# A gated DeltaNet stage: the inversion rounds as 64x64 products on two quarters of TensorE, a one-transpose decay row, and the state chain's links over the whole step

## The chip, the cores and the metric

The kernel runs on the 8 cores of one Trainium2 chip, as one program on each core; the cores are two dies of four. The metric is the device time of the slowest core, in microseconds (us). Each core has TensorE (PE), VectorE (DVE), ScalarE (ACT), GpSimd (POOL) and SyncE (SP), which issues DMAs. Each engine works through its own instructions in order and waits on semaphores for the others. A float32 product is two passes over the array here, and each pass is one weight load (PEld) and one matmul record (PE) in the trace; a transpose of float32 data, and a product of float32r data, is one. The kernel splits float32 weights and activations into a high and a low float32r part and makes three such products of them.

## The reference

One layer of a hybrid decoder, for 1024 tokens of width 1024. Of its parts only the DeltaNet branch bears on the change. Per head (8 heads of width 128) it takes q, k and v from a projection and a causal convolution with four taps, normalizes q and k, and then works in chunks of 64 tokens:

```python
    n = -jnp.einsum('bhncd,bhnsd->bhncs', kb, k) * dec_strict
    t = unit_lower_inverse(n)
...
def unit_lower_inverse(n):
    t = jnp.eye(C, dtype=n.dtype) + n
    p = n
    for _ in range(int(math.log2(C)) - 1):
        p = p @ p
        t = t + t @ p
    return t
...
        v_new = u_n - jnp.einsum('bhcd,bhde->bhce', w_n, state)
        o_n = jnp.einsum('bhcd,bhde->bhce', qd_n, state) + jnp.einsum('bhcs,bhse->bhce', qk_n, v_new)
        state = gt_n[..., None, None] * state + jnp.einsum('bhcd,bhce->bhde', kd_n, v_new)
```

So each chunk has a matrix n that is strictly lower triangular, of which powers are taken by squaring; and the state is carried from chunk to chunk. After this branch come the windowed attention, the merge, the cross-attention and the feed-forward layer, which the change does not touch.

## The kernel before

The kernel takes chunks of 128 tokens, 8 to a head (numbered c = 0 to 7), each as two blocks of 64 with a correction for the quarter between them. `deltanet` (line 642) runs 8 steps, g = 0 to 7, one for each head. A step does three things side by side:

- It prepares head g: the products of k with itself, the decays, the matrix n, and its inverse in six rounds, r = 0 to 5 (the loop at line 862 on PE).
- It runs the state chain of head g-1 (so step 0 has none, and the chain of head 7 runs in the next stage, with other banks). The chain is 22 links in a fixed order, `LINKS` (line 487): of each chunk, `r` (state times the keys, then DVE L608), `v` (times the inverse, then ACT L588) and `s` (the state's update, then DVE L616). Each link is one float32 product on PE, two records, and one operation on DVE or ACT that the next link waits for. The last two chunks are the core's own ones, and their links also add to the output (L555, L566, L575). `pe_link`, `dve_link` and `act_link` emit link i on each engine.
- It projects the input for head g+1: 40 pieces of three float32r products each (L232, L233, L234), which the order of PE spreads over 18 places, `share()`, by the list `CUTS`; ACT copies the results out (`copy_proj`), DVE makes the convolutions (L995 and three times L998 for each of k, v and q), and ACT applies silu (L948). In step 7 there is no head 8, and pieces of the attention's value projection (L253 to L255) stand in those places, by `EARLY_CUTS`.

The order of work is written out by hand for each engine, in `pe_step`, `act_step`, `dve_step` and `pool_step`. On PE a step begins with transposes of k (L816) and q (L819), a share, the products of k with itself (L825, 16 records, into both halves of bank pair DA), another share of six pieces, the products of q and k (L831), the transposes of the decay row (L837), and the decay row of q (L839 and L842, six records), for which DVE has to have made `rowA` and `rowQ` (semaphore `rows_done`, set by L1120). Then come a share, the transposes of v (L849) and of n (L854), a share, and the rounds.

A round r is, on PE: for j = 0 and 1 (four chunks each) four products of 128x128 (L880 for r = 0, L882 for 1 to 4, L885 for 5), each followed by a link; a share; four transposes (L895) of the new powers; a link; a share; and a link. The stationary operand of a product is `p_full`, 128 by 128 with the power of each block on its diagonal and zeros in the other two quarters; the moving one is `pd`, the power and the sum of the inverse side by side, 64 columns each. ACT copies each result's power back (L1070), DVE adds the rest to the sum (L1176), and after the transposes ACT (L1076, j = 0) and DVE (L959, j = 1) put the blocks back into `p_full`; the next round waits for `p_full_done`. Round 5 is followed by small transposes (L904) and 64x64 products (L909, L919) for the quarter between the blocks, and by the copies of the inverse into `nT` (ACT L1099, L1100; DVE L1196). Links stand at slots `4 * r + i`, that is, all 22 from round 0 to the first half of round 5's. The links' products go to the second half of DA, and their output to the second half of DB. At the end of a step ACT copies the projection of q (L932), then the diagonal of the inverse (L1099, L1100), and applies silu to q; DVE makes the convolutions of q and of v, and with the next step the sums of squares (L1108), a copy (L1110), and the rows.

## Time and profile before

| | |
|---|---|
| Time before, median of 3 runs | 907.25 us (906.83 to 907.86) |
| Profiled execution, its own time | 915.45 us |
| Its span on the slowest core | 914.4 us (the other cores 907.9 to 914.2) |
| PE busy | 872.2 us, 95% of the span |
| DVE, ACT, POOL busy | 621.6 (68%), 506.6 (55%), 49.5 us (5%) |
| DeltaNet steps 0 to 7 | from some 52 us to 490 us of the span |
| One of the steps 1 to 6 | 54.4 to 55.0 us |
| Granted TensorE clock, steps 0 to 6 | 1.00 |

The busy time of PE counts each matmul from its start to a modelled end, and the matmuls overlap; so a stretch can show PE at 99% where it waited for a few tenths of a microsecond here and there. The start of a matmul record and the start of the next give the pace. The time of the profiled execution is 8.2 us above the median of the unprofiled ones.

### The profile page before, as it was taken

What the parts mean: (1) busy time and instruction counts of PE and PEld (TensorE: products, weight loads), DVE (VectorE), ACT (ScalarE), POOL (GpSimd) and SP (SyncE); (2) the same over time, 40 slices, a digit from 0 to 9 for tenths busy, and PEclk for the clock granted to TensorE, in tenths of its full rate; (3) what the DMA queues carried; (4) which work ended last, traced back from release to release, by engine and by line L of the source; (5) the groups of instructions that cost most, each with busy time, mean ns of one, the idle gap of its engine ahead of it and who ended that gap; (6) DMA issues with size and microseconds to landing.
All of it is one profiled execution on the core that took longest, in us unless ns stands there. A gap on an engine that the chain in (4) does not pass through costs nothing.

```text
span 914.4 us, 16164 instructions; the slowest of 8 cores (907.9 to 914.4 us)
## 1 busy us (share of the span) xinstructions
PE 872.2 (95%) x5072; PEld 744.5 (81%) x5072; DVE 621.6 (68%) x981; ACT 506.6 (55%) x912; POOL 49.5 (5%) x63
## 2 busy tenths in 40 slices
PE   5999999999999999999799999999999999799996
PEld 4887888888888888888687889886887998588885
DVE  4456675856768576675746656759957954778877
ACT  5254555546455554555534275548775764657564
POOL 1020020201102020020200000000000000000000
PEclk9999999999999999999999999999999889988888
DMA  8410101100010010002112258537769995599990
GB/s 260 148 29 19 48 24 27 44 24 25 24 48 24 24 47 22 27 24 65 53 31 85 92 150 248 176 125 231 230 199 302 331 332 193 161 285 323 325 326 30
DMA packets 34113, 118.47 MB, mean 130 GB/s; under 512 B 4208, under 2 KB 5616, under 8 KB 34032
## 3 DMA queue, kind: packets, MB, share of 16 engines
q1 hardware_dynamic: 33024, 113.78, 39.1%
q0 software_dynamic: 1008, 3.67, 1.4%
q8 instruction: 44, 0.72, 0.3%
q14 instruction: 37, 0.30, 0.1%
HBM read 116.91 MB, written 0.52 MB: 128 GB/s over the span
## 4 chain that ended last, share of the span: by engine, by line
PE 90%; DVE 4%; issue 2%; ACT 2%; DMA 1%; DVEq 0%; ACTq 0%; SPq 0%
PE PP L232 7%; PE PP L234 7%; PE PP L233 7%; PE PP L253 6%; PE PP L255 6%; PE PP L254 6%; PE DA L882 4%; PE DB L882 3%; PE ai_p L234 2%; PE ai_p L232 2%; PE ai_p L233 2%; PE DC L895 2%; PE DA L562 2%; PE SC L253 2%; PE ai_p L253 2%
## 5 line engine op out<-in xcount | busy, mean ns | idle before, releaser
L227 DVE TENSOR_TENSOR wlo<-raw,whi 128x1024 fp32r<-128x1024 f32 x114 | 140.0, 1248 | 54.2 <-ACT whi L222 53.1
L222 ACT ACTIVATE whi<-raw 128x1024 fp32r<-128x1024 f32 x114 | 117.7, 1053 | 21.6 <-DMA raw<-in_weights 17.1
L232 PE MATMUL PP<-xh,whi 128*128 128x512 f32 (+2 forms) x320 | 126.5, 395 | 0.7 <-ACTq L1233 0.7
L234 PE MATMUL PP<-xh,wlo 128*128 128x512 f32 (+2 forms) x320 | 116.5, 364 | 0.0
L233 PE MATMUL PP<-xl,whi 128*128 128x512 f32 (+2 forms) x320 | 116.1, 363 | 0.0
L253 PE MATMUL PP<-whi,xh 128*128 128x512 f32 x166 | 72.0, 434 | 2.6 <-DVE wlo L227 1.4
L234 PEld LDWEIGHTS PP<-xh,wlo 128*128 128x128 f32 x320 | 61.2, 191 | 9.8
L255 PE MATMUL PP<-whi,xl 128*128 128x512 f32 x166 | 68.6, 413 | 0.0
L254 PE MATMUL PP<-wlo,xh 128*128 128x512 f32 x166 | 68.6, 413 | 0.0
L232 PEld LDWEIGHTS PP<-xh,whi 128*128 128x128 f32 x320 | 61.8, 193 | 7.3 <-issue 0.8
L233 PEld LDWEIGHTS PP<-xl,whi 128*128 128x128 f32 x320 | 61.7, 193 | 6.0
L1076 ACT ACTIVATE dn_p_full<-DC 64x256 f32<-64x256 f32 x80 | 30.2, 378 | 39.1 <-PE DC L895 38.5
L227 DVE TENSOR_TENSOR xl<-raw,xh 128x1024 fp32r<-128x1024 f32 x38 | 45.1, 1221 | 6.2 <-ACT xh L222 5.1
L253 PEld LDWEIGHTS PP<-whi,xh 128*128 128x128 f32 x166 | 33.9, 204 | 10.5 <-issue 4.6
L253 PE MATMUL PP<-xh 128*128 128x512 f32 x90 | 40.4, 449 | 2.0 <-DVE xl L227 1.2
L222 ACT ACTIVATE xh<-raw 128x1024 fp32r<-128x1024 f32 x38 | 38.7, 1050 | 5.9 <-PE PP L255 2.8
L1070 ACT ACTIVATE dn_pd<-DA 128x256 f32<-128x256 f32 x40 | 15.3, 384 | 47.6 <-PE DA L880 24.1
L255 PEld LDWEIGHTS PP<-whi,xl 128*128 128x128 f32 x166 | 33.7, 203 | 7.4
L959 DVE COPY dn_p_full<-DC 64x256 f32<-64x256 f32 x80 | 34.1, 427 | 7.8 <-PE DC L895 6.6
L254 PEld LDWEIGHTS PP<-wlo,xh 128*128 128x128 f32 x166 | 34.0, 205 | 6.1 <-issue 0.2
L882 PE MATMUL DA<-dn_pd,dn_p_full 128*128 128x128 f32 x256 | 36.0, 283 | 3.0 <-ACT dn_p_full L1076 2.1
L616 DVE SCALAR_TENSOR_TENSOR K<-K,gtot_e,DA 128x128 f32<-128x128 f32 x42 | 14.6, 348 | 34.5 <-PE DA L567 34.5
(413 smaller groups left out, 2084.5 us busy)
## 6 DMA issues: line engine op xcount, KB each, us to landing
raw<-in_weights SPq DMA_DIRECT2D x153, 512.0 KB, 5.4
pr<-in_weights SPq DMA_DIRECT2D x20, 512.0 KB, 7.1
oa<-in_weights SPq DMA_DIRECT2D x10, 512.0 KB, 7.4
qT<-in_weights SPq DMA_DIRECT2D x10, 512.0 KB, 7.3
ga<-in_weights SPq DMA_DIRECT2D x10, 512.0 KB, 6.7
xn<-in_x_frame SPq DMA_DIRECT2D x8, 512.0 KB, 11.8
turned_p<-in_ln_g POOLq DMA_DIRECT2D x3, 512.0 KB, 6.6
turned_p<-in_ln_b POOLq DMA_DIRECT2D x3, 512.0 KB, 7.8
```

The costliest lines, as they stand in the source:

```text
L222: act.activation(split_part(k, u, 0), tiles(k.raw[raw_slot(u)]), ACT.Copy).then_inc(k.w_rounded, 1)
L227: dve.tensor_tensor(split_part(k, u, 1), tiles(k.raw[raw_slot(u)]), split_part(k, u, 0).bitcast(F32), ALU.subtract).then_inc(k.w_split, 1)
L232: pe.matmul(out, w_hi, x_hi, start=first, stop=False)
L233: pe.matmul(out, w_hi, x_lo, start=False, stop=False)
L234: return pe.matmul(out, w_lo, x_hi, start=False, stop=last)
L253: pe.matmul(out, h, hi[:, c, :], start=first and i == 0, stop=False)
L254: pe.matmul(out, h, lo[:, c, :], start=False, stop=False)
L255: done = pe.matmul(out, l, hi[:, c, :], start=False, stop=last and i == 1)
L562: pe.matmul(bank.v, ch(s.nT[b], c), s.rbuf[:, :] if c else ch(s.vb[b], 0), start=True, stop=True).then_inc(s.v_done, 1)
L882: last = pe.matmul(tiles(out, CHUNK), p_full[:, c, :], pd[:, :, i, j, :], start=True, stop=True)
L959: last = copy(diag(p_full, e, j), turned[:, :, BLOCKS[e]])
L1076: spread_p(lambda out, src: act.activation(out, src, ACT.Copy), 0, blocks=(j,))
```

## The change

1. The products of the rounds. `p_full` [128, 8, 128] becomes `p_blocks` [128, 8, 64], without the zero quarters. Each product of 128x128 becomes two of 64x64, block 0 on partitions 0 to 63 and block 1 on 64 to 127, that is on opposite quarters of the array, one after the other, into the same bank. The moving operand leaves out the columns that are zero in round r: the first 2 ** r of each of its 64-column halves (none for r = 0). The memory clears of `p_full` and `no` go.
2. The decay row of q. DVE adds the own positions' decay into `rowQ` itself, from a table `own_gam` that is made once ahead of the steps; PE then needs one transpose in place of three float32 products.
3. The state chain. Its 22 links stand at slots 0 to 7 in the front of the step (`FRONT = 8`), and 8 to 21 in the rounds, three to a round, none in round 5. The first ones of head g's chain on DVE (1 and 2) stand in the convolution of v at the end of step g. The products of k with itself and the transposed n now use the first half of DA and the second half of DB (`NN`), so that the second half of DA is the chain's alone; they moved behind the decay rows. Shares are cut more finely in the front (two of six pieces become four of three); the rounds keep theirs.
4. Order. On DVE taps 2 and 3 of the convolution of k move into round 0. On ACT the copies of the inverse's diagonal stand ahead of the copy of q's projection.

```diff
-        p_full = sb("dn_p_full", [P, TT, P])
+        p_blocks = sb("dn_p_blocks", [P, TT, CHUNK])
...
-        QROW = slice(HALF, HALF + P)
+        QROW = slice(2 * P, 3 * P)
+
+
+        NN = (DA[:, 0:HALF], DB[:, HALF:2 * HALF])
...
-        CUTS = (0, 3, 6, 12, 18, 24, 25, 26, 27, 28, 29, 30, 31, 32, 33, 36, 37, 38, PIECES)
+        CUTS = (0, 3, 6, 9, 12, 15, 18, 24, 25, 26, 27, 28, 29, 30, 31, 32, 33, 36, 37, 38, PIECES)
...
+        FRONT = 8
+
+        def zeros(r):
+
+
+            return 2 ** r if r else 0
+
         def slot(r, i):
-
-            return 4 * r + i
+            return FRONT + 3 * r + i if r < 5 else len(LINKS)
...
             after(pe, k.chain.t_done, 2 * g)
+            pe_link(k, pe, chain_bank, g - 1, 0)
             after(pe, k.chain.o_copied, g - 1)
...
             pe.transpose(DA[:, 0:P], qT[:, :], k.ident[:, :]).then_inc(s.turned, 1)
+            pe_link(k, pe, chain_bank, g - 1, 1)
             share()
-
-            pe.wait_ge(s.squared, 2 * g + 2)
-            after(pe, k.chain.s_done, UPDATES * (g - 1))
-            for c in range(TT):
-                last = pe.matmul(ch(DA, c), ch(kT[b], c), ch(kT[b], c), start=True, stop=True)
-            last.then_inc(s.kk_done, 1)
+            pe_link(k, pe, chain_bank, g - 1, 2)
             share()
+            pe_link(k, pe, chain_bank, g - 1, 3)
+            share()
...
             for c in range(TT):
                 last = pe.transpose(ch(DC, c), rowA[:, c:c + 1].broadcast_to([P, P]), k.ident[:, :])
             last.then_inc(s.an_rows, 1)
-            pe.matmul(DB[:, QROW], rowQ[:, 0:1].broadcast_to([P, P]), k.ident[:, :], start=True, stop=False)
             for c in range(OWN_CHUNKS):
-                t = FIRST_OWN_CHUNK + c
-                last = pe.matmul(DB[:, QROW], k.gam[:, g, t:t + 1].broadcast_to([P, P]), k.own_place[:, c, :],
-                                 start=False, stop=c == OWN_CHUNKS - 1)
-            last.then_inc(s.aq_rows, 1)
+                last = pe.matmul(ch(DB, c), ch(kT[b], FIRST_OWN_CHUNK + c), qT[:, :], start=True, stop=True)
+            last.then_inc(s.qk_done, 1)
+            pe.transpose(DB[:, QROW], rowQ[:, 0:1].broadcast_to([P, P]), k.ident[:, :]).then_inc(s.aq_rows, 1)
+            pe_link(k, pe, chain_bank, g - 1, 4)
+            pe.wait_ge(s.squared, 2 * g + 2)
+            for c in range(TT):
+                last = pe.matmul(ch(NN[c // 4], c % 4), ch(kT[b], c), ch(kT[b], c), start=True, stop=True)
+            last.then_inc(s.kk_done, 1)
+            pe_link(k, pe, chain_bank, g - 1, 5)
+            share()
+            pe_link(k, pe, chain_bank, g - 1, 6)
             share()
...
                     for i in range(4):
-                        c = 4 * j + i
-                        out = DD[j][:, i * P:(i + 1) * P]
-                        if r == 0:
-                            last = pe.matmul(out[:, 0:CHUNK], p_full[:, c, :], pd[:, 0, i, j, :], start=True, stop=True)
-                        elif r < 5:
-                            last = pe.matmul(tiles(out, CHUNK), p_full[:, c, :], pd[:, :, i, j, :], start=True,
-                                             stop=True)
-                        else:
-                            last = pe.matmul(out[:, CHUNK:P], p_full[:, c, :], pd[:, 1, i, j, :], start=True, stop=True)
+                        for b2 in BLOCKS:
+                            turned_p = p_blocks[b2, 4 * j + i, :]
+                            out = DD[j][b2, i * P:(i + 1) * P]
+                            if r == 0:
+                                last = pe.matmul(out[:, 0:CHUNK], turned_p, pd[b2, 0, i, j, :], start=True, stop=True)
+                            elif r < 5:
+                                last = pe.matmul(tiles(out, CHUNK)[:, :, zeros(r):], turned_p, pd[b2, :, i, j, zeros(r):],
+                                                 start=True, stop=True)
+                            else:
+                                last = pe.matmul(out[:, CHUNK + zeros(r):P], turned_p, pd[b2, 1, i, j, zeros(r):],
+                                                 start=True, stop=True)
                     last.then_inc(s.dd_done, 1)
                     pe_link(k, pe, chain_bank, g - 1, slot(r, j))
...
                 pe_link(k, pe, chain_bank, g - 1, slot(r, 2))
                 share()
-                pe_link(k, pe, chain_bank, g - 1, slot(r, 3))
...
             act_chain_end(k, act, chain_bank, g - 1)
-            copy_proj(act, h, Q, 0)
             for j in range(2):
...
                 act.activation(diag(tiles(nT[b][:, :]), 1, j), half(1, j, 1), ACT.Copy).then_inc(k.chain.t_diagonal, 1)
+            copy_proj(act, h, Q, 0)
             silu(act, h, Q)
...
             dve.tensor_tensor(kde[:, :], colB[:, :], k.gtot[:, g, :], ALU.add).then_inc(s.rows_done, 1)
+            dve_link(k, dve, chain_bank, g - 1, 4)
...
+            dve_link(k, dve, chain_bank, g - 1, 5)
...
             conv(dve, h, Q)
-            conv(dve, h, V)
+            conv(dve, h, V, (0, 1))
+            if h < HEADS:
+                dve_link(k, dve, chain_bank, g, 1)
+            conv(dve, h, V, (2,))
+            if h < HEADS:
+                dve_link(k, dve, chain_bank, g, 2)
+            conv(dve, h, V, (3,))
```

On ACT, links 0, 3 and 6 stand at the head of the step, behind the logarithm (L1026) and behind the exponential of `x2` (L1051). On DVE link 7 stands behind the product with `beta` (L1152).

## Rows read from the trace of the kernel before

**Rows 1.** The page: the chain that ended last, and one group (busy, mean ns).

```profile
PE 90%; DVE 4%; issue 2%; ACT 2%; DMA 1%; DVEq 0%; ACTq 0%; SPq 0%
L616 DVE SCALAR_TENSOR_TENSOR K<-K,gtot_e,DA 128x128 f32<-128x128 f32 x42 | 14.6, 348 | 34.5 <-PE DA L567 34.5
```

**Rows 2.** Windows: steps 2 and 7; length, busy us (x instructions) per engine, clock, DMA.

```profile
156.10:210.50 54.40, 54.24 (x390) 47.67 (x389) 37.22 (x75) 29.53 (x71) 5.04 (x4) 1.00 0.10 30
429.20:485.90 56.70, 49.82 (x349) 42.45 (x347) 36.82 (x74) 26.56 (x66) 5.44 (x4) 0.97 0.17 50
```

**Rows 3.** Groups by line and form, 60 to 480 us: busy us, mean ns, idle before.

```profile
L882 PE MATMUL DA<-dn_pd,dn_p_full 128*128 128x128 f32 x256 | 36.0, 283 | 3.0 <-ACT dn_p_full L1076 2.1 <-issue 0.9
...
L880 PE MATMUL DB<-dn_pd,dn_p_full 128*128 128x64 f32 x64 | 8.2, 270 | 0.1
```

**Rows 4.** Timeline of rounds 3 and 4 of step 1: start us, length us, instructions merged.

```profile
142.51 0.97 PEld L882 LDWEIGHTS DA<-dn_pd,dn_p_full 128*128 128x128 f32 x8
142.54 1.13 PE L882 MATMUL DA<-dn_pd,dn_p_full 128*128 128x128 f32 x8
...
143.76 1.13 PE L882 MATMUL DB<-dn_pd,dn_p_full 128*128 128x128 f32 x8
...
145.66 0.60 PE L895 MATMUL DC<-ident,dn_pd 128*128 128x128 f32 x4
...
147.47 1.13 PE L882 MATMUL DA<-dn_pd,dn_p_full 128*128 128x128 f32 x8
```

**Rows 5.** Timeline of step 0, which has no links: transposes, then the next round.

```profile
83.21 0.63 PE L895 MATMUL DC<-ident,dn_pd 128*128 128x128 f32 x4
...
85.06 0.57 PE L882 MATMUL DA<-dn_pd,dn_p_full 128*128 128x128 f32 x3 [0.53 <-ACT dn_p_full L1076]
```

**Rows 6.** Timeline of the 64x64 work at the end of step 1.

```profile
155.30 0.28 PE L234 MATMUL PP<-xh,wlo 128*128 128x260 f32 x1
...
155.51 0.41 PE L904 MATMUL DA<-ident,dn_pd 64*64 64x64 f32 x4
...
156.08 0.68 PE L909 MATMUL DC<-dn_pd,dn_no 64*64 64x64 f32 x16
...
157.67 0.22 PE L919 MATMUL DB<-dn_x,dn_d 64*64 64x64 f32 x1
...
157.69 0.22 PE L919 MATMUL DA<-dn_x,dn_d 64*64 64x64 f32 x1
...
158.02 0.22 PE L919 MATMUL DB<-dn_x,dn_d 64*64 64x64 f32 x1
...
158.17 0.39 PE L232 MATMUL PP<-xh,whi 128*128 128x260 f32 x1
```

**Rows 7.** One line, L1756 (cross-attention, float32): duration ns min/median/max, forms.

```profile
L1756 PE MATMUL SC<-K,qT x24: 483/486/592, 619.8 to 659.7; 128*128 128x384 f32 x16, 128*128 128x512 f32 x8
```

**Rows 8.** Timeline of ACT at the end of step 1.

```profile
153.14 1.28 ACT L948 ACT_TABLE_LOAD   x1
154.44 1.06 ACT L948 ACTIVATE kT<-kT 128x1024 f32<-128x1024 f32 x1
...
156.02 0.38 ACT L1092 ACTIVATE dn_d<-DA 64x256 f32<-64x256 f32 x1 [0.36 <-PE DA L904]
```

**Rows 9.** Timeline from the end of step 1 to the rows of step 2.

```profile
159.32 0.39 ACT L932 ACTIVATE dn_xq<-PP 128x260 f32<-128x260 f32 x1 [1.49 <-PE PP L234]
159.60 0.40 ACT L1099 ACTIVATE K<-dn_pd 64x256 f32<-64x256 f32 x1
...
162.24 4.06 DVE L998 SCALAR_TENSOR_TENSOR dn_vT<-xpad,cw,dn_vT 128x1024 f32<-128x1024 f32 x3
...
164.25 1.95 PE L825 MATMUL DA<-kT 128*128 128x128 f32 x16
...
169.76 0.17 DVE L1120 TENSOR_TENSOR dn_kde<-dn_colB,gtot 128x8 f32<-128x8 f32 x1
...
170.22 0.61 PE L831 MATMUL DB<-dn_qT,kT 128*128 128x128 f32 x4
```

More of the change, by code:

```diff
@@ L668, in deltanet @@
         rowQ = sb("dn_rowQ", [P, 1])
+        own_gam = sb("dn_own_gam", [P, HEADS])
         colB = sb("dn_colB", [P, TT])
@@ L819, in pe_step @@
             pe.transpose(DA[:, 0:P], qT[:, :], k.ident[:, :]).then_inc(s.turned, 1)
+            pe_link(k, pe, chain_bank, g - 1, 1)
             share()
-            pe.wait_ge(s.squared, 2 * g + 2)
-            after(pe, k.chain.s_done, UPDATES * (g - 1))
-            for c in range(TT):
-                last = pe.matmul(ch(DA, c), ch(kT[b], c), ch(kT[b], c), start=True, stop=True)
-            last.then_inc(s.kk_done, 1)
+            pe_link(k, pe, chain_bank, g - 1, 2)
+            share()
+            pe_link(k, pe, chain_bank, g - 1, 3)
             share()
             pe.wait_ge(s.kn_copied, g + 1)
-            for c in range(OWN_CHUNKS):
-                last = pe.matmul(ch(DB, c), ch(kT[b], FIRST_OWN_CHUNK + c), qT[:, :], start=True, stop=True)
-            last.then_inc(s.qk_done, 1)
             pe.wait_ge(s.rows_done, g + 1)
@@ L1132, in dve_step @@
             dve.wait_ge(s.aq_exp, g + 1)
-            after(dve, k.chain.o_done, g - 1)
             for c in range(OWN_CHUNKS):
@@ L1175, in dve_step @@
                         dve.wait_ge(s.dT_added, 10 * g + 2 * (r - 2) + j + 1)
[L1176 to L1177 removed]
+                    d = half(1, j)[:, :, zeros(r):]
+                    dve.tensor_tensor(d, tiles(DD[j][:, 0:HALF])[:, :, CHUNK + zeros(r):P], d, ALU.add).then_inc(s.dT_added, 1)
                 if r == 5:
                     continue
[L1180 to L1184 removed]
+                dve.wait_ge(s.p_turned, 5 * g + r + 1)
+                spread_p(dve.tensor_copy, 1)
+                dve_link(k, dve, chain_bank, g - 1, slot(r, 2))
+                if r == 0:
+                    conv(dve, h, K, (3,))
                 if r == 2:
@@ L1225, in _ @@
             pe.wait_ge(k.set_up.gam_read, 2)
+            pe.wait_ge(k.set_up.small_loaded, 16 * k.set_up.SMALL)
+            for c in range(OWN_CHUNKS):
+                last = pe.matmul(DC[:, 0:HEADS], k.own_place[:, c, :], k.gam[:, :, FIRST_OWN_CHUNK + c],
+                                 start=c == 0, stop=c == OWN_CHUNKS - 1)
+            last.then_inc(s.own_gam_done, 1)
             for g in range(HEADS):
@@ L1245, in _ @@
             conv(dve, 0, V)
+            dve.wait_ge(s.own_gam_done, 1)
+            dve.tensor_scalar(own_gam[:, :], DC[:, 0:HEADS], -0.5 * math.log(P), None, ALU.add).then_inc(s.own_gam_read, 1)
+            dve.wait_ge(s.own_gam_read, 1)
             for g in range(HEADS):
```

47 lines of the change are left out of this document (22 added, 25 removed).

## The prediction

> **What bounds the kernel now.** I read the chain of waits first: 90% of the span on it is TensorE [rows 1]. Then the windows, one for each DeltaNet step: step 2 takes 54.40 us with TensorE busy for 54.24, at a granted clock of 1.00, the full 2.4 GHz; step 7 takes 56.70 with only 49.82 busy [rows 2]. So steps 1 to 6, which are alike, look bound by TensorE, and step 7 by the latency between engines. But "busy" counts each matmul to its modelled end, so I went to the groups and the timeline for starts. A 128x128 float32 record with 128 moving columns and one with 64 last almost the same, 283 and 270 ns [rows 3]. Eight weight loads take 0.97 us, the last of them 0.19, so they start 0.111 us apart [rows 4]. I take 0.111 us as the price of a record: 0.89 for a group of four products, 0.22 for a link.
>
> In a round two distances matter [rows 4]. From the first group to the transposes it is 145.66 - 142.54 = 3.12 us, which is what TensorE has to do: two groups, two links, a share. From the transposes to the next round it is 147.47 - 145.66 = 1.81 us. Step 0 has no links, and there the same distance is 85.06 - 83.21 = 1.85 us, with 0.53 us idle until ScalarE has put the powers back [rows 5]. So the second distance is a latency of ScalarE's copies, and links within it are free.
>
> Ahead of a step's decay rows the other engines are nearly as late as TensorE: VectorE ends the last row at 169.76 + 0.17 = 169.93, and TensorE comes to the rows' place at 170.22 [rows 9]. The margin is 0.29 us. That is the place which the change touches most.
>
> **The products of the rounds.** The closest thing in the trace is L919, 64x64 on alternating quarters, with banks DA and DB in turn. Its records start some 0.03 us apart [rows 6]: 0.06 us for a pair, one on each quarter. Only 64 columns move there. What 124 columns cost is shown by L1756: 486 ns for 384 columns and 592 for 512 [rows 7], so 0.83 ns a column, and 0.104 us for a record of 124. If the quarters work side by side, a pair costs the larger of 0.06 and its columns. A group is then 8 pairs:
> - round 0 (64 columns): 0.48 instead of 0.84, as L880 runs slightly ahead of 0.89;
> - rounds 1 to 4 (124, 120, 112 and 96 columns): 0.83, 0.80, 0.75 and 0.64 instead of 0.89;
> - round 5 (32 columns): 0.48 instead of 0.84.
> Twelve groups to a step: 2 x (0.36 + 0.06 + 0.09 + 0.14 + 0.25 + 0.36) = 2.5 us less.
>
> **What a change of shape costs.** Before L904, the first 64x64 work, the matmul in front starts at 155.30 and L904 at 155.51: 0.21 us, where a 260-column product otherwise takes 0.12, so 0.095 more. After the last L919 at 158.02 the next 128x128 product starts at 158.17: 0.15 instead of 0.03, so 0.12 more [rows 6]. Every link between two groups is 128x128, so each round 0 to 4 changes shape four times. The entry into its first group lies within the 1.85 us of latency and is free; two exits and one entry are not: 0.335 us a round. As bounds I keep nothing (the loads are fetched ahead after all) and 0.54 (after each exit the second record is late as well, by up to 0.1 us).
>
> The first distance of a round so changes by: round 0, -0.72 + 0.335 = -0.39; round 1, -0.12 + 0.335 = +0.21; round 2, -0.18 + 0.335 = +0.15; round 3, -0.28 + 0.335 + 0.22 = +0.27, since an output product of the chain comes one round earlier; round 4, -0.50 + 0.335 = -0.16. In all +0.1 us a step (bounds -1.6 and +1.1). The second distance stays at 1.85: the link that leaves it was free. Round 5 gets shorter by over 1 us with its two links gone, but there ScalarE is the later one: table load, silu (to 155.50), then the copies for L919 from 156.02, with only 0.36 us idle before them [rows 8]. It gains nothing on TensorE's account.
>
> **From the end of a step to its rows.** ScalarE's chain from the table load at 153.14 on: silu ends at 155.50 [rows 8]; two copies of 0.38; two small operations of the chain's end, at the 0.35 of an operation of that size [rows 1]; now first four copies of the inverse's diagonal at 0.40, then q's projection, 0.39 [rows 9]. It ends at 155.50 + 0.76 + 0.70 + 1.60 + 0.39 = 158.95 instead of 159.71: the 1.49 us that ScalarE idled for TensorE are filled. From there to the last row VectorE takes 169.93 - 159.71 = 10.22 us of convolutions (three taps of 4.06 us alone), sums and copies [rows 9]. The change puts links 1 and 2 among the taps, 2 x 0.35 us. The rows are there at 158.95 + 10.22 + 0.70 = 169.87, and TensorE starts some 0.3 us later, at 170.16 instead of 170.22: -0.06. TensorE itself would be there over 1 us sooner, because the products of k (16 records, 1.78 us) have gone from this stretch and four links (0.89) have come. That is the new wait, in front of L837's transposes; what is queued behind it is the whole rest of TensorE's step.
>
> **From the rows to the rounds.** Here TensorE gets the 16 records, 16 x 0.111 = 1.78 (one burst of L825 lasts 1.95 to its end [rows 9]), four links, 0.89, and loses five of the six records of q's decay row, 0.56: +2.11 us. Shares are the same. VectorE waits for links 4 and 5 here, up to 2 us, but what it makes (the decays, n) is wanted only after two shares and the products, so I leave it at 0, with +1 as the far end.
>
> **The sum.** A step of the six: -0.06 + 2.11 + 0.1 = +2.1 us, or 12.8 us in all. Step 0 has no links to put in front (+1.2 us from the products of k) and gains in the rounds without links between the groups and at the end, about -1.5: -0.3. Step 7 waits on latency in its front, where eight links now fill the gaps; two VectorE links in its chain cost 0.7, and round 5 saves 1.2: -0.5. The table `own_gam`, the memory clears that go and the halves that the products are written to cost nothing: they lie beside TensorE's first projections. The two taps of k that move into round 0 (2.7 us of VectorE) run beside the groups and the share there. Together +12.0 us. The profiled execution is 915.45 (span 914.4 and 1.05 around it), 8.2 above the median; the same difference on it makes 927.4, and on the median of 907.25 it makes 919.2.
>
> **Rivals.**
> 1. TensorE stays the only bound. For it: it shows 99.7% in step 2 [rows 2], and its records fall by 0.56 + 2.5 us a step. Then the step loses those 3.1 and pays 5 x 0.335 = 1.7 for changes of shape: -1.4 us, in eight steps -11, or 896. Against it: margin 0.29 us. It decides at the rows: they must be ready over 1 us earlier than I have them.
> 2. The two quarters don't work side by side. L909's 16 records go to one bank, from one half of the rows, at 0.03 us [rows 6], and L919's come from both halves but go to two banks. Both halves into one bank, as in the new groups, no row shows. In turn, a pair costs twice as much: 3.98 x 2 = 8 us a step more, 64 in all: 980.
> This is also the place of a rule: the Trainium skill, TensorEngine Tiling (Array Packing), section Restrictions and Gotchas, says that different row tiles cannot access the same PSUM bank simultaneously. By it the groups would cost double, as just worked out; the trace neither bears it out nor rules it out.
> 3. Shape changes at the far bound, 0.54 us a round: +1 us a step, 925.
> 4. The columns cost nothing extra: a pair stays at 0.06 us whatever moves. Then rounds 1 to 4 fall by another 2 us a step, to 907: no change.
>
> **Chances.** The forecast, 912 to 923: 0.52. Rival 3 or a later VectorE in the front, 923 to 933: 0.10. Rival 2: 0.05. Rival 1 and mixtures that end under 905.4: 0.26. Rival 4 and what else ends within 0.2% of 907.25 (1.8 us, about what can be told from no change): 0.07. So faster 0.26, same 0.07, slower 0.67. The forecast's own range is 912 to 923; with the faster rival, because a margin of 0.3 us carries the argument, I give 894 to 932.
>
> **What would show it.** In the profile of the changed kernel: a wait of about 1 us before the transposes of `dn_rowA` in each step, released by the last row on VectorE, and groups of round 1 near 0.83 us; some 0.15 us between the last 64x64 record and the link behind it; steps of 56.5 us with rounds no shorter than now, and the stretch from the rows to round 0 2.1 us longer. I am wrong if the rows come before TensorE does, or if groups with 124 columns take 0.5 or 1.7 us.

## The result, and the profile after

The changed kernel takes 922.53 us (median of four runs, 921.26 to 923.49) against 907.04 us (four runs, 906.00 to 907.86) for the kernel before beside it: a ratio of 1.0172, 95% interval 1.0156 to 1.0188. The change made the kernel 1.7% slower. With the forecast's +12.0 us this median would give 919.0; the result is 3.5 us above that.

The whole time also moves with the granted clock after the DeltaNet steps. The profiled execution of before had 0.95 over its span, that of after 0.97 to 0.99, so the two profiled times (915.45 and 922.24 us) lie closer together than the medians. In steps 0 to 6 both kernels have the full clock. I therefore compare the steps themselves: from the first transpose of k in step 0 to the first product between the blocks (L919 before, L935 after) in step 7. The median over the eight cores is 432.7 us before (432.5 to 434.3) and 447.7 after (447.2 to 448.1). These 15.0 us are nearly all of the 15.5 us between the medians.

One step of the six (means over steps 1 to 6 of the medians over the cores, from the starts of the records in the trace), us:

| Stretch | before | after | difference | forecast |
|---|---|---|---|---|
| last products between the blocks to the place of the rows | 12.63 | 13.22 | +0.59 | } -0.06 |
| round 5 to the last products | 4.98 | 4.02 | -0.96 | } |
| place of the rows to round 0 | 12.11 | 14.34 | +2.23 | +2.11 |
| rounds 0 to 4 | 24.81 | 25.28 | +0.47 | +0.1 |
| step | 54.53 | 56.85 | +2.32 | +2.1 |

The "place of the rows" is where TensorE takes up L831 before and L845 after. Step 0 got 0.8 us shorter (forecast 0.3), step 7 got 1.9 us longer (forecast 0.5 shorter).

The lines of after that answer to those of before. The page's chain, and one group of VectorE [rows 1]:

```profile
PE 75%; DVE 9%; issue 8%; ACT 5%; DMA 3%; DVEq 0%; SPq 0%; ACTq 0%
L617 DVE SCALAR_TENSOR_TENSOR K<-K,gtot_e,DA 128x128 f32<-128x128 f32 x42 | 14.5, 346 | 18.4 <-PE DA L568 17.5
```

TensorE's share of the chain fell from 90% to 75%, VectorE's rose from 4 to 9 and "issue" from 2 to 8: other engines now end some waits. The window of step 2, from its first transposes on (length, busy us and instructions of PE, PEld, DVE, ACT and POOL, clock, DMA), which answers to [rows 2]:

```profile
160.66:217.50 56.84, 53.79 (x478) 44.43 (x477) 35.80 (x75) 29.79 (x70) 5.57 (x4) 1.00 0.10 26
```

Where TensorE was busy for all but 0.16 us of a step, it is now idle for 3.05. The groups of products by form, 60 to 500 us (busy, mean ns, idle before), which answer to [rows 3]:

```profile
L896 PE MATMUL DA<-dn_pd,dn_p_blocks 64*64 64x64 f32 x128 | 5.4, 224 | 1.4 <-DVE K L1177 1.4
L898 PE MATMUL DA<-dn_pd,dn_p_blocks 64*64 64x124 f32 x128 | 8.5, 270 | 2.3 <-ACT dn_p_blocks L1093 2.3
L898 PE MATMUL DA<-dn_pd,dn_p_blocks 64*64 64x96 f32 x128 | 7.0, 247 | 1.1 <-ACT dn_p_blocks L1093 0.5
```

The two halves of [rows 4] in the timeline of round 1 of step 2 (start, length, instructions merged):

```profile
189.64 1.06 PE L898 MATMUL DA<-dn_pd,dn_p_blocks 64*64 64x124 f32 x16 [0.29 <-ACT dn_p_blocks L1093]
190.63 0.49 PE L554 MATMUL DA<-K 128*128 128x128 f32 x2
191.05 1.06 PE L898 MATMUL DB<-dn_pd,dn_p_blocks 64*64 64x124 f32 x16
192.05 0.49 PE L563 MATMUL DA<-K 128*128 128x128 f32 x2
192.29 0.47 PE L232 MATMUL PP<-xh,whi 128*128 128x512 f32 x1
...
193.07 0.60 PE L912 MATMUL DC<-ident,dn_pd 128*128 128x128 f32 x4
```

Group, exit, link, entry, group. By the starts of the single records a pair of 124 columns follows the pair before it after 0.106 us. A group takes 0.99 us up to the link behind it; 16 records at half of 0.106 us make 0.85 of that, and most of the rest is the exit. The link takes 190.63 to 191.05, 0.42 us, where its two records are worth 0.22: its second record comes 0.10 us late, and the first record of the next group 0.09. From the first group to the transposes it is 193.07 - 189.64 = 3.43 us, against 3.01 to 3.12 before in rounds 1 to 3.

TensorE, VectorE and ScalarE around the rows of step 2, which answer to [rows 9]:

```profile
158.97 0.39 ACT L948 ACTIVATE dn_xq<-PP 128x260 f32<-128x260 f32 x1
...
170.01 0.17 DVE L1137 TENSOR_TENSOR dn_kde<-dn_colB,gtot 128x8 f32<-128x8 f32 x1
...
170.43 1.06 PE L845 MATMUL DC<-ident,dn_rowA 128*128 128x128 f32 x8 [1.13 <-DVE dn_kde L1137]
...
172.10 1.06 PE L854 MATMUL DA<-kT 128*128 128x128 f32 x8
...
172.45 0.35 DVE L617 SCALAR_TENSOR_TENSOR K<-K,gtot_e,DA 128x128 f32<-128x128 f32 x1 [2.27 <-PE DA L568]
```

The new wait is there, 1.13 us in this step, and it stands in each step. Waits of after, steps 1 to 6 (us in total, times, longest):

```profile
DVE K L609 <- PE DA L554: 37.0, 36, 2.3
...
PE DC L845 <- DVE dn_kde L1137: 7.0, 6, 1.3
...
PE DA L898 <- ACT dn_p_blocks L1093: 5.9, 18, 0.5
```

### The profile page after: what moved, and what is told of

It reads as the page before. It is cut to its first block, busy times and chain, and to the rows that moved or that the text cites. A ratio compares the mean times of both kernels' runs of the same rounds, so it can differ in the third digit from the quotient of the medians.

```text
span 921.2 us, 17616 instructions; the slowest of 8 cores (906.7 to 921.2 us)
## 1 busy us (share of the span) xinstructions
PE 857.8 (93%) x5804; PEld 710.5 (77%) x5804; DVE 613.9 (67%) x982; ACT 507.7 (55%) x912; POOL 51.4 (6%) x61
## 4 chain that ended last, share of the span: by engine, by line
PE 75%; DVE 9%; issue 8%; ACT 5%; DMA 3%; DVEq 0%; SPq 0%; ACTq 0%
PE PP L253 5%; PE PP L232 5%; PE PP L254 5%; PE PP L255 5%; PE PP L234 5%; PE PP L233 5%; PE DA L898 3%; PE DB L898 3%; DVE dn_vT L1014 2%; PE ai_p L232 2%; PE ai_p L234 2%; PE ai_p L233 2%; PE DC L912 2%; PE DA L563 2%; PE DA L554 2%
## 5 line engine op out<-in xcount | busy, mean ns | idle before, releaser
L975 DVE COPY dn_p_blocks<-DC 64x256 f32<-64x256 f32 x80 | 34.2, 427 | 25.7 <-PE DC L912 25.2
L1093 ACT ACTIVATE dn_p_blocks<-DC 64x256 f32<-64x256 f32 x80 | 30.2, 378 | 30.8 <-PE DC L912 30.4
L1087 ACT ACTIVATE dn_pd<-DA 128x256 f32<-128x256 f32 x40 | 15.4, 384 | 49.8 <-PE DA L898 27.2
L898 PEld LDWEIGHTS DA<-dn_pd,dn_p_blocks 64*64 64x64 f32 x512 | 25.6, 132 | 21.8 <-issue 21.8
L898 PE MATMUL DA<-dn_pd,dn_p_blocks 64*64 64x96 f32 (+3 forms) x512 | 31.7, 261 | 8.9 <-ACT dn_p_blocks L1093 8.3
```

Of the source, the lines that this page charges most:

```text
L898: last = pe.matmul(tiles(out, CHUNK)[:, :, zeros(r):], turned_p, pd[b2, :, i, j, zeros(r):], start=True, stop=True)
L975: last = copy(p_blocks[BLOCKS[e], 4 * j:4 * j + 4, :], turned[:, :, BLOCKS[e]])
L1093: spread_p(lambda out, src: act.activation(out, src, ACT.Copy), 0, blocks=(j,))
```

## The experiments

The theory after the first comparison: the stretch in front of the rounds grew because the products of k stand behind the rows now, and the quarters give back what they save in changes of shape. The rival for the first half: the eight links in the front are the cost. The rival for the second: the quarters cost nothing, and links or waits do. "Steps" is the stretch of 432.7 us defined above; its spread over the cores is below 2 us in nine of the fourteen kernels and 4.8 us at most. "Rounds" is round 0 to round 5 of one of the steps 1 to 6. The ratios are to the kernel before, run beside each on the same chip; its own median was 907.04 to 907.99 us beside most, 902.30 beside the three kernels with a 64x64 pair, with links back, and with quarters where they pay, and 916.80 beside the last, so times are compared by ratio only.

| Kernel | ratio (95%) | steps, us | to before | rounds |
|---|---|---|---|---|
| before | 1 | 432.7 | | 24.81 |
| after | 1.0172 (1.0156 to 1.0188) | 447.7 | +15.0 | 25.28 |
| after, full products | 1.0164 (1.0106 to 1.0221) | 448.1 | +15.4 | 24.59 |
| before, quarters alone | 1.0078 (1.0053 to 1.0103) | 439.2 | +6.5 | 26.22 |
| before, row alone | 0.9986 (0.9949 to 1.0023) | 431.5 | -1.2 | 25.04 |
| after, products of k ahead of the rows | 1.0153 (1.0059 to 1.0248) | 443.8 | +11.1 | 25.29 |
| after, groups back to back | 1.0119 (1.0055 to 1.0183) | 443.7 | +11.0 | 24.58 |
| before, row, quarters, groups back to back | 1.0185 (1.0165 to 1.0205) | 446.9 | +14.2 | 28.00 |
| the same with full products | 1.0234 (1.0210 to 1.0259) | 453.0 | +20.3 | 28.11 |
| before, row, taps moved | 0.9965 (0.9932 to 0.9998) | 431.1 | -1.6 | 24.95 |
| before, row, quarters where they pay | 0.9954 (0.9942 to 0.9966) | 428.7 | -4.0 | 25.14 |
| before, one 64x64 pair behind each group | 1.0365 (1.0345 to 1.0384) | 463.0 | +30.3 | 28.85 |
| after, all links back in the rounds | 1.0193 (1.0176 to 1.0209) | 449.5 | +16.8 | 26.20 |
| before, row, quarters where they pay, round 5 together, taps | 0.9952 (0.9934 to 0.9970) | 426.9 | -5.8 | 25.06 |

### One part at a time

Full products in the changed kernel:

```diff
-                        for b2 in BLOCKS:
-                            turned_p = p_blocks[b2, 4 * j + i, :]
...
+                            last = pe.matmul(tiles(out, CHUNK), p_full[:, c, :], pd[:, :, i, j, :], start=True,
+                                             stop=True)
```

> The changed kernel with its first part undone: the round products are 128x128 again on p_full, all columns moved; chain, order and decay row stay as changed. Theory A (the loss is the order: products of k and four links behind the rows, and a wait for VectorE ahead of them; the quarters about break even): rounds 0 to 5 take 24.5 to 24.8 us instead of 25.3 in each step, the stretch from the rows to round 0 stays at 14.3, about 918 us. Rival B (the quarters with their changes of shape are the loss): the rounds fall by 2 us a step, about 907 us.

The steps change by 0.4 us of 15. The quarters are neutral in the changed kernel as a sum, and not the reason for its time. The sum has two sides: with the quarters the rounds of a step are 0.69 us longer (25.28 against 24.59) and round 5 is 0.55 shorter, in all 0.27 us more for each of the steps 1 to 6, and step 0, which has no links, is 2.1 us shorter.

The quarters alone in the kernel before (the same edit the other way round):

> The kernel before with the first part alone: round products as two 64x64 products on opposite quarters, without zero columns; the chain keeps four links to a round. Theory A: rounds 0 to 5 get 0.3 to 0.8 us longer a step (changes of shape), the short round 5 gives back less than that since ScalarE is the later one there, about 909 us, 907 to 913. Rival B: 918 to 922 us. A third theory, C (it is the quarters that gain and the chain's order that loses all): 895 us.

Here they cost 6.5 us, between the two expectations: the rounds grow by 1.4 us a step. Only in step 0, where no link stands between the groups, do they shrink, from 22.46 to 21.03. The timeline of TensorE, round 1 of step 1 of this kernel:

```profile
130.59 1.06 PE L886 MATMUL DA<-dn_pd,dn_p_blocks 64*64 64x124 f32 x16
131.58 0.49 PE L567 MATMUL DA<-K,dn_kn 128*128 128x128 f32 x2
132.00 1.06 PE L886 MATMUL DB<-dn_pd,dn_p_blocks 64*64 64x124 f32 x16
133.00 0.49 PE L553 MATMUL DA<-K,dn_kbg 128*128 128x128 f32 x2
133.24 0.47 PE L232 MATMUL PP<-xh,whi 128*128 128x512 f32 x1
```

The same 0.99 and 0.42 us as in the changed kernel, with another order of work around them. They go with the sequence of a small group, a link and a small group, whatever stands around it.

The decay row alone:

```diff
-            pe.matmul(DB[:, QROW], rowQ[:, 0:1].broadcast_to([P, P]), k.ident[:, :], start=True, stop=False)
-            for c in range(OWN_CHUNKS):
...
+            pe.transpose(DB[:, QROW], rowQ[:, 0:1].broadcast_to([P, P]), k.ident[:, :]).then_inc(s.aq_rows, 1)
```

> The kernel before with the second part alone: own_gam table, one transpose for the decay row of q. TensorE is the bound between the rows and round 0 there, so five records of 0.111 us less a step, 8 steps: 4.5 us less, about 902.5 us. If that stretch were bound by VectorE and ScalarE instead, no change (907).

Five records fewer a step, 0.56 us by their pace, bring 0.34 us from the rows to round 0, and 0.23 of these come back in the rounds: 1.2 us in all steps. I suspected VectorE's convolution ahead of its first links, so its taps 2 and 3 moved into round 0:

```diff
-            conv(dve, h, K)
+            conv(dve, h, K, (0, 1))
```

> The kernel before with the one-transpose decay row, and with two of the four taps of the convolution of K moved into round 0 on VectorE. Theory A (VectorE's convolution ahead of its share of the first links is what hid the gain of the row): rows to round 0 fall to about 10.9 us a step and the rounds stay at 24.8, the time about 902.5. Rival (the row's gain is lost elsewhere, in the links or on ScalarE): the step stays at 54.4 us and the time at 906.7; if the taps are late for K, the rounds grow and it is slower than that.

The rounds give back 0.09 us a step, and the steps 0.4 us. The suspicion explains a small part at most; where the other 0.35 us of the row's 0.56 us per step go stays open.

### The front of the step

The products of k ahead of the wait for the rows, in the changed kernel:

```diff
             pe.wait_ge(s.kn_copied, g + 1)
+            pe.wait_ge(s.squared, 2 * g + 2)
+            for c in range(TT):
+                last = pe.matmul(ch(NN[c // 4], c % 4), ch(kT[b], c), ch(kT[b], c), start=True, stop=True)
+            last.then_inc(s.kk_done, 1)
             pe.wait_ge(s.rows_done, g + 1)
```

> The changed kernel with one thing moved: the 16 records of k with itself stand ahead of the wait for the decay rows instead of behind it. Theory A: they fill the wait of some 1.2 us in front of the rows' transposes and leave the TensorE-bound stretch behind it 1.8 us shorter; rows come to TensorE 0.5 us later: 1.3 us less a step, about 912 us. Rival B: that stretch has slack, no change from 922.

The wait for the rows is gone, and the way to them is 0.47 us longer, as expected. But the stretch behind them lost 0.9 us and not 1.78. With the products gone, link 5 stands right behind link 4, and its TensorE part waits for VectorE's part of link 4 (waits of this kernel, core 0, steps 2 to 6):

```profile
PE DA L554 <- DVE K L617: 3.4, 5, 0.7
```

0.7 us in each step, with everything of TensorE queued behind it. So one wait took the other's place. The opposite edit, all links back in the rounds and the products of k left behind the rows:

```diff
-            return FRONT + 3 * r + i if r < 5 else len(LINKS)
+            return 4 * r + i
```

> The changed kernel with all links of the state chain back in the rounds, four to a round as in the kernel before; the quarters, the decay row, the banks of the products of k with itself and their place behind the decay rows stay. It tells the place of the links from the place of those products. Theory A (what lengthens the step is that the products of k stand behind the wait for the rows; the eight links in the front are only moved work): rows to round 0 about 13.2 us, the rounds as with the quarters alone, 26.2, the step about 56.8 as in the changed kernel, the time 920 to 924. Rival (the links in the front are the cost, with their waits for VectorE): rows to round 0 below 12.5 us, the step below 56 and the time below 917.

449.5 us, 1.8 more than the changed kernel: the theory, not the rival. Together with the first experiments this makes a table of steps against the kernel before, all with quarters, row and taps:

| | links in the rounds | eight links in the front |
|---|---|---|
| products of k ahead of the rows | +4.9 (6.5 - 1.2 - 0.4, not run as one) | +11.1 |
| products of k behind the rows | +16.8 | +15.0 |

Moving the products costs 11.9 us with the links in the rounds, and 3.9 with eight links in the front. Moving the links costs 6.2 with the products ahead, and gains 1.8 with them behind, since they fill part of the wait. The corner that is a sum of single runs also lacks the new banks, the finer shares and ScalarE's new order, which the other three have; what these cost by themselves is not shown. What the products and the links cost behind the rows shows in the stretch itself, though (medians of steps 1 to 6): from the rows to round 0 it is 11.72 us with the row alone, 13.45 with the products of k behind the rows and the links back, 1.73 more where the 16 records are worth 1.78, and 14.34 in the changed kernel, 0.89 more, which is the price of four links.

### What a change of shape costs

To measure the price by itself, the kernel before got one pair of 64x64 products of 32 columns behind each group, which writes again what is there:

```diff
+                    if r < 5:
+                        for b2 in BLOCKS:
+                            last = pe.matmul(DD[j][b2, 3 * P:3 * P + 32], p_full[b2, 4 * j + 3, b2], pd[b2, 0, 3, j, 0:32], start=True, stop=True)
```

> The kernel before, and behind each group of four 128x128 products of rounds 0 to 4 one pair of 64x64 products of 32 columns, on opposite quarters, which writes again what is there already. It adds no more than four records, 0.06 us by the pace of the short 64x64 products, and one change of shape and back. Theory A (a change of shape and back costs 0.22 to 0.31 us on TensorE): 0.28 to 0.37 us a group on TensorE's path, of which a round shows the first group's in full and the second's without the way back, so about 0.5 us a round: the rounds of steps 1 to 6 grow from 24.8 to about 27.3 us and the time by 18 to 20 us, to about 926. Rival (the shape costs nothing of itself, and the quarters lose time in another way): the rounds grow by 0.06 to 0.12 us a round, at most 0.6 us a step, and the time is 907 to 912.

The time went up by 3.65%, more than either had it. Timeline of TensorE, round 3 of step 1:

```profile
140.38 1.13 PE L882 MATMUL DA<-dn_pd,dn_p_full 128*128 128x128 f32 x8 [0.16 <-issue]
141.44 0.30 PE L888 MATMUL DA<-dn_pd,dn_p_full 64*64 64x32 f32 x4
141.68 0.49 PE L553 MATMUL DA<-K,dn_kbg 128*128 128x128 f32 x2
142.00 1.06 PE L882 MATMUL DB<-dn_pd,dn_p_full 128*128 128x128 f32 x8
142.99 0.30 PE L888 MATMUL DB<-dn_pd,dn_p_full 64*64 64x32 f32 x4
143.22 0.49 PE L562 MATMUL DA<-K,dn_nT 128*128 128x128 f32 x2
```

Group to group is 1.62 us where [rows 4] have 143.76 - 142.54 = 1.22. So the excursion costs 0.40 us on TensorE's path; its four records are worth 0.12 of that, and the change of shape and back 0.28. A narrower window, 141.4 to 141.7 us, leaves the last of the eight by itself:

```profile
141.24 0.28 PE L882 MATMUL DA<-dn_pd,dn_p_full 128*128 128x128 f32 x1
141.44 0.30 PE L888 MATMUL DA<-dn_pd,dn_p_full 64*64 64x32 f32 x4
```

The entry is 141.44 - 141.24 = 0.20 us where 0.11 would do, so 0.09. From the first small record to the link it is 0.24 us, 0.12 more than the four records are worth: the exit. The part that I had not counted is behind it: 141.68 to 142.00 is 0.32 us for a link of two records, 0.10 more than 0.22, as its second record is late. (The three make 0.31; the next group's first record follows its link some 0.03 us sooner than in the kernel before.) Both groups' 0.40 us show in a round, since ScalarE waits for the last record of each: 4.04 us over five rounds of a step, 0.81 a round. In step 0, without links, it is 3.52.

In the changed kernel, the groups of a round back to back:

```diff
                     last.then_inc(s.dd_done, 1)
-                    pe_link(k, pe, chain_bank, g - 1, slot(r, j))
+                pe_link(k, pe, chain_bank, g - 1, slot(r, 0))
                 share()
+                pe_link(k, pe, chain_bank, g - 1, slot(r, 1))
```

> The changed kernel, with both 64x64 groups of a round issued back to back: one change of matrix shape in and out instead of two, the first link behind both groups, the second behind the next products, and VectorE's share of each link and of the halves' sums put in the same order; the third tap of the convolution of K goes ahead of round 0. Nothing is taken out of the work. Theory A (the price of the quarters in the changed kernel is the changes of shape between them and the links, about 0.5 us a round at each entry): the rounds from the first product of round 0 to that of round 5 fall from 25.3 to about 23.3 us a step, the time to about 907. Rival (the changes of shape are covered by waits for VectorE and for the transposes anyway): the rounds stay within 0.4 us of 25.3 and the time stays at 920 to 924.

The rounds lose 0.7 us a step, a third of what I expected. From the first group to the transposes rounds 1 to 4 fall by 0.18, 0.19, 0.35 and 0.09 us; and the second distance, which was 1.82 to 1.86, grows to 1.89 and 2.05 after rounds 2 and 3. In the kernel before the same order, with four links, was to be the best version:

> The kernel before with the quarters without zero columns and the one-transpose decay row, but with its own chain of four links in a round, the two 64x64 groups of a round back to back, and two taps of the convolution of K moved from ahead of round 0 into it. The spread state chain is left out. Theory A (each change of shape costs, and two groups together pay it once): rounds about 23.0 us a step where the kernel before has 24.8, rows to round 0 about 11.0, the end of the DeltaNet steps some 13 us earlier, the time about 893. Rival (the change of shape is paid in full even once, or the order of the links between is what counts): rounds 24.8 or more, the time 905 to 910.

> The same kernel as the one with adjacent 64x64 groups and four links a round, but with the 128x128 products of the kernel before in place of the quarters. It tells what the quarters themselves are worth in that order. Theory A: without quarters the rounds stay near 24.8 us a step, as in the kernel before, and the time is about 905; the quarters are worth 10 us when adjacent. Rival (the order alone brings whatever gain there is): this kernel and the one with quarters are within 3 us of each other.

Both are far slower than before. Timeline of TensorE, with VectorE's part of one link, rounds 3 and 4 of step 1 of the one with quarters:

```profile
144.31 0.49 PE L563 MATMUL DA<-K,dn_nT 128*128 128x128 f32 x2
...
145.37 0.46 PE L568 MATMUL DA<-K,dn_kn 128*128 128x128 f32 x2
145.67 0.60 PE L900 MATMUL DC<-ident,dn_pd 128*128 128x128 f32 x4
146.01 0.35 DVE L617 SCALAR_TENSOR_TENSOR K<-K,gtot_e,DA 128x128 f32<-128x128 f32 x1 [0.58 <-PE DA L568]
...
146.50 0.46 PE L554 MATMUL DA<-K,dn_kbg 128*128 128x128 f32 x2 [0.23 <-DVE K L617]
...
147.72 0.46 PE L563 MATMUL DA<-K,dn_nT 128*128 128x128 f32 x2
```

Links follow each other every 1.1 to 1.2 us here, with a wait ahead of L554. From L568 to L554 it is 1.13 us, of which VectorE's operation is 0.35 and the rest passes before it starts and after it ends: that is as fast as the chain goes here. The groups of products between the links were the cover of that latency. Without them the distance from the transposes to the next round grows from 1.8 to 2.2 us to 2.3 to 2.5, more than a change of shape costs. My reading "one change of shape less" had left out what stands between two links. But the pair of kernels answers its question: in this order the quarters gain 6.1 us (446.9 against 453.0, where I had expected 10), in the order of before they cost 6.5. Not much of the gain is in rounds 0 to 4 of the steps 1 to 6, though: these are 0.10 us shorter a step with quarters (28.00 against 28.11), where in the order of before they are 1.4 us longer. The rest is round 5, 0.68 us a step, and step 0, 2.0 us. What the quarters bring depends on whether 128x128 work stands between the groups, and without it rounds 0 to 4 only break even.

### Quarters only where they pay

That leaves step 0, which has no links, and round 5, whose second group is soon followed by other 64x64 work. The edit on the kernel with the one-transpose row:

```diff
+        def small(g, r):
+            return g == 0 or r == 5
...
+                        if small(g, r):
+                            for b2 in BLOCKS:
+                                turned_p = p_full[b2, c, b2]
```

> The kernel before with the one-transpose decay row, and with 64x64 products (leaving out the zero columns, taken from the diagonal quarters of the full stationary operand) only where few changes of shape come with them: in all rounds of step 0, which has no links, and in round 5 of each step, whose last group is followed by other 64x64 work. Rounds 0 to 4 of steps 1 to 7 keep the 128x128 products. Theory A (quarters gain where no 128x128 link stands between them): step 0 gets some 2.2 us shorter, each other step 0.2, and with the row's 1.8 us the DeltaNet steps end some 5 us earlier than in the kernel before: about 902. Rival (the quarters in round 5 lose what they gain): 904 to 905.

897.23 us (895.94 to 897.95, six runs) against 902.30 beside it, ratio 0.9954, 0.9942 to 0.9966. It beats both kernels, and the steps end 4.0 us earlier than before, where I had expected some 5: the row brought 1.2 of them and not 1.8. Step 0, round 1, TensorE:

```profile
79.35 1.06 PE L890 MATMUL DA<-dn_pd,dn_p_full 64*64 64x124 f32 x16 [0.52 <-ACT dn_p_full L1094]
80.22 1.04 PE L890 MATMUL DB<-dn_pd,dn_p_full 64*64 64x124 f32 x16
81.19 0.50 PE L232 MATMUL PP<-xh,whi 128*128 128x512 f32 x1
```

A group in 0.87 us with nothing between it and the next, against 0.89 for the full products. The rounds of step 0 went from 22.46 to 21.02 us, and round 5 from 3.50 to 3.29 in the other steps. One more step in the same direction, both groups of round 5 together with the two links behind them, and the taps in round 0:

> The kernel before with the decay row in one transpose, quarters in step 0 and in round 5 only, and now both groups of round 5 back to back, with its two links behind them and around the share, so that one change of shape falls away; taps 2 and 3 of the convolution of K in round 0. Theory A (each change of shape and back saved in round 5 is worth some 0.2 us, and in step 7, where the attention's pieces stand in the shares, 0.6): round 5 up to the first product between the blocks falls from 3.29 to about 3.1 us a step and from 4.05 to 3.45 in step 7; the DeltaNet steps end 1.5 to 2 us earlier than with quarters alone in those places, 0.7% faster than the kernel before. Rival (VectorE's link behind its two sums, one later than now, is what the next step's chain waits for): no change against that kernel, 0.5% faster than before.

Round 5 went to 3.11 us and in step 7 to 3.75 (theory A had 3.45), and the steps to 426.9: 1.8 us below the kernel before it, as theory A has it. The moved taps are part of that; alone they brought 0.4 us. The ratio, 0.9952 (0.9934 to 0.9970), can't be told from 0.9954 and is the rival's 0.5%; the gain shows in the steps alone.

## Why the prediction was right or wrong

**The sign, the place and most of the size held.** A wait of about 1 us came up before the transposes of `dn_rowA`, released by the last row (6 times 1.2 us against "about 1"). The stretch from the rows to the rounds grew by 2.23 us against +2.11, and what was put behind the rows explains it: 1.73 us for the products of k and 0.89 for four links, less 0.40 (0.34 by the means) for the shorter decay row, which I had at 0.56. Taking the products back ahead of the rows gains only 3.9 us in the changed kernel, since the wait of link 5 for link 4 comes up in its place.

**The quarters: the pace held, the price of the shape was undersized.** A pair of 124 columns takes 0.106 us against 0.104, so both quarters work side by side in one bank. Rival 2 (980 us; 64 us on top of the forecast make 983), by which each group would have doubled, is out. The Trainium skill, TensorEngine Tiling (Array Packing), section Restrictions and Gotchas, says that different row tiles cannot access the same PSUM bank simultaneously. By this trace, with its 0.106 us for two records, that does not hold for opposite quarters. But the term of 0.335 us a round was too small: the first distances (medians over steps and cores) changed by -0.21, +0.41, +0.37, +0.38 and +0.04 where the forecast had -0.39, +0.21, +0.15, +0.27 and -0.16, in sum +0.99 instead of +0.1. With the savings of the forecast left as they are, that makes 0.51 us a round for the changes of shape instead of 0.335, next to the far bound (+1.1, 0.54 us a round) and so rival 3's mechanism. The entry and the exit held: the entry, which I took from one place, L904, at 0.095, measures 0.09 behind full products too. What I had kept for the bound only is the term that was missing: the second record behind each exit comes 0.10 us late, twice a round, and the second pair behind an entry 0.05 (191.05 and 191.21 in the timeline above, by single records). In round 0 the link's latency can come out from under the shorter group: L609 on VectorE starts at 186.40 in step 2 and TensorE waits 0.36 us for it, the only wait of this kind in the six steps on that core.

**"The second distance stays at 1.85" missed the other way.** Before, it was 1.82, 2.01, 1.83, 1.82 and 2.19 us in the five rounds; I had read it from one round. After, with one link less in it, it is 1.82 four times and 1.86: 0.53 us less a step. It hid more than half of the error in the price of the shape, and the rounds came out at +0.47 instead of +0.1.

**"Round 5 gains nothing" missed too.** It became 0.96 us shorter up to the last products. ScalarE's chain is no fixed end there. Counted from the transposes of round 4, its copies for the last products start at 4.85 us instead of 5.63: the 0.36 us in which it waited for TensorE are gone, the 0.26 us of a link's copy (L588) too, and its table load starts 0.17 us sooner, as no link stands between the copies of round 4. The stretch behind took 0.59 us back, as rows wait for VectorE. Together -0.37 us against -0.06.

**Step 7 was wrong in sign**: +1.9 us instead of -0.5, from a stretch that went from 10.46 to 14.37 us, here from the transposes of `dn_rowA` (L837, L845) to round 0. I had eight links fill gaps there. Windows in step 7 of after (columns as above):

```profile
451.00:455.20 4.20, 0.44 (x2) 0.03 (x2) 3.07 (x7) 2.96 (x6) 0.00 (x0) 0.90 0.00 0
455.20:458.40 3.20, 3.19 (x15) 3.20 (x16) 0.00 (x0) 2.21 (x5) 1.90 (x1) 0.50 0.00 0
```

And its timeline there:

```profile
455.21 1.94 PE L845 MATMUL DC<-ident,dn_rowA 128*128 128x128 f32 x8 [3.77 <-DVE dn_kde L1137]
...
458.82 0.35 DVE L617 SCALAR_TENSOR_TENSOR K<-K,gtot_e,DA 128x128 f32<-128x128 f32 x1 [3.87 <-PE DA L568]
...
461.51 0.39 PE L554 MATMUL DA<-K,dn_kbg 128*128 128x128 f32 x2
...
462.08 0.29 DVE L609 SCALAR_TENSOR_TENSOR K<-DA,dn_vb 128x128 f32<-128x128 f32 x1 [0.18 <-PE DA L554]
462.29 2.15 DVE L1148 SCALAR_TENSOR_TENSOR dn_x<-DC,dn_colB,neg_strict 128x128 f32<-128x128 f32 x8
```

Links 4 and 5 stand in VectorE's order ahead of L1148, which makes the decays. TensorE comes to link 5 only behind the rows and the products of k, and at half speed for part of them, so L1148 starts 7.3 us after the last row (454.96; 6.7 to 7.3 on the eight cores). With the links back in the rounds, the same VectorE needs 3.3 us for that, though TensorE waits and slows down there as well: 4.9 us of waiting, and a granted clock of 0.54 in the 3 us behind it (VectorE, step 7 of that kernel):

```profile
458.96 0.17 DVE L1127 TENSOR_TENSOR dn_kde<-dn_colB,gtot 128x8 f32<-128x8 f32 x1
...
462.47 2.14 DVE L1136 SCALAR_TENSOR_TENSOR dn_x<-DC,dn_colB,neg_strict 128x128 f32<-128x128 f32 x8
```

and rows to round 0 take 10.42 us in it. So the missed step is the one where I left VectorE's waits for links 4 and 5 "at 0, with +1 as the far end": in step 7 the two kernels differ by 3.9 us there. In the steps 1 to 6 the 0 held: L1148 starts 4.5 us after the last row there instead of 3.3, and that lies within what TensorE has to do. The rounds and round 5 gave 2 us of it back in step 7.

**The sum.** Six steps at +2.32 instead of +2.1, step 0 at -0.8 instead of -0.3, step 7 at +1.9 instead of -0.5: +15.0 instead of +12.0. The measured time lies 0.5 us below the upper end of the forecast's range, and that it lies inside is partly luck. The second distance and round 5 took 0.84 us off each step that I had not seen; without them, and with the same price of the shape, the six steps would be 5 us longer, and the time 927 to 928 us. Rival 1 (TensorE as the only bound) is out: TensorE waits 1.1 to 1.3 us for the rows in each of the six steps. Rival 4 (columns free) is out, as 124 columns take 0.106 us a pair and 64 take 0.058.

## What to carry to other kernels

Quarter-size products in place of a block-diagonal one gain by short moving sides: next to nothing at 124 columns, about half of the time at 64. Count the changes of shape they bring (here 0.28 us for one and back, 0.40 with four tiny records), and use them where their neighbours have the same shape or where the entry falls into a wait. Before work is moved behind a wait that has a margin of 0.3 us, ask what had filled it; and before links of a serial chain are spread or packed, count the time between two of them (1.1 to 1.2 us here) and every operation that stands behind each in the other engine's order. Where a change has parts, time them one by one: here, the row and the quarters in 26 of 96 groups were a gain, of 4.0 us of the 432.7 in the steps (the row's own 1.2 us lie within the noise of the whole time), and the rest a loss.

## What the runs showed of the hardware

- The change between 128x128 and 64x64 float32 work, by the starts of single records: behind full products the first small record comes 0.09 us late (0.20 us in place of 0.11), and the second pair of 124 columns another 0.05; the way back costs 0.10 to 0.12, and the second large record behind it another 0.10 (0.21 in place of 0.11). A link of two records between two small groups takes 0.42 us in place of 0.22, the same in the changed kernel and in the one with quarters alone.
- Opposite quarters write into one PSUM bank side by side. In the rounds of the changed kernel (core 0, medians) pairs follow each other after 0.106 us for 124 columns, 0.103, 0.096 and 0.083 for 120, 112 and 96, and 0.058 for 64 and for 32. A full record takes 0.112 us with 128 moving columns and with 64. The Trainium skill, TensorEngine Tiling (Array Packing), section Theoretical Speedup, gives up to 2 times for a small dimension of 64. The trace agrees where 64 columns move (0.112 against 0.058, 1.9 times) and not where 124 do: there sixteen small records take 0.87 us in place of eight large ones in 0.89, as the block-diagonal operand had already put two blocks into one product.
- TensorE's granted clock: after 3.8 us in which it waited for the rows of step 7 it was 0.50, that is 1.2 GHz, for the next 3.2 us while it was fully busy, and eight transposes took 1.73 us instead of 0.89. On all eight cores the clock fell in that place, on core 0 up to 461.1 us. In the kernel before it fell in step 7 too: over the whole step it is 0.94 to 0.97 on the eight cores, in both kernels. In steps 1 to 6, with waits of 1.3 us at most, it stayed at 1.00.
